# Gate biases added on the vector engine, normalisation by halves, and another order of layer 1's first projection

### What is the reference?

```python
def adaln(cond, w_ada, b_ada):
    m = jax.nn.silu(cond) @ w_ada + b_ada
    return jnp.split(m, 6, axis=-1)

def first_block(x, c, ctx, c_ctx, w_ada, b_ada, g_mix, g_ffn, w_in, ...):
    for l in range(DEPTH):                       # 2
        update_ctx = l < DEPTH - 1
        sh1, sc1, gt1, sh2, sc2, gt2 = [m[:, None, :] for m in adaln(c, w_ada[l], b_ada[l])]
        csh1, csc1, cgt1, csh2, csc2, cgt2 = adaln(c_ctx, w_ada[l], b_ada[l])
        h = rms_norm(x, g_mix[l]) * (1 + sc1) + sh1
        hc = rms_norm(ctx, g_mix[l]) * (1 + csc1) + csh1
        ...                                      # projections and attention from h and hc
        x = x + gt1 * (o @ w_out[l])
        x = x + gt2 * swiglu(rms_norm(x, g_ffn[l]) * (1 + sc2) + sh2, w_gate[l], w_up[l], w_down[l])
        if update_ctx:
            ...
            ctx = ctx + cgt1 * (oc @ w_out[l])
            ctx = ctx + cgt2 * swiglu(rms_norm(ctx, g_ffn[l]) * (1 + csc2) + csh2, w_gate[l], w_up[l], w_down[l])
    return rms_norm(x, g_final)

def hybrid_layer(x, norm_g, w_in, w_br_a, w_br_b, w_br_c, w_out, cos, sin):
    h = rmsnorm(x, norm_g)
    proj = h @ w_in
    ...                                          # three attention branches, gated and merged
    return x + merged @ w_out
```

### Which lines change?

The gates' bias is no longer added by matmuls into the block's PSUM bank. Two rows of `gates` (zeroed by GpSimd, then loaded by a broadcast transfer) hold it, and the vector engine adds it as it takes the block out. The closing two-column product of the other blocks goes too. The norms work on halves of 512 columns: squares with a sum each, the two sums added on GpSimd, scaling in two halves, and TensorE turns tile by tile and half by half. `row_order` sets the order of squares and scalings. For the context rows of the last feed-forward product of layer 0, the second addition goes from the vector engine to GpSimd. In layer 1's first projection block the second half's first group comes before the context stream is turned, and in a first gate/up product the context is turned after one more group.

```diff
@@ -230,6 +229,18 @@
                 return (4, 5, 6, 7)
             return (5, 6, 7, 2) if step == "norm1b" and l == 0 else (5, 6, 7, 3)
 
+        def row_order(step, l):
+
+            found = []
+            for a_, b_ in [X, C] if step == "norm1" or (step == "norm1b" and l == 0) else [X]:
+                if step == "norm1b" or (step, l) in (("norm2", 1), ("final", 1)):
+                    found.append([(a_, 0), (b_, 0), (a_, 1), (a_, None), (b_, 1), (b_, None)])
+                elif (step, l) == ("norm1", 1):
+                    found.append([(a_, 0), (a_, 1), (b_, 0), (a_, None), (b_, 1), (b_, None)])
+                else:
+                    found.append([(a_, 0), (a_, 1), (b_, 0), (b_, 1), (a_, None), (b_, None)])
+            return found
+
         def splits_beside(step, l):
 
             done = slot_of(ada_slots(l) - 1, *beside_slots(l)) // 2 + 1
...
@@ -658,25 +680,14 @@
                 n = ada_n[0]
                 at = n % 2 if at is None else at
                 o = bank(at)
-                gate = b // 2 in (2, 5)
                 for k in range(KC):
                     if k % 4 == 0:
                         arrive(unit[0] + k // 4)
                     mm = pe.matmul(o[32 * (k % 4):32 * (k % 4) + 32, :], csil[:, k, :],
                                    raw3(unit[0] + k // 4, 512)[:, k % 4, :],
-                                   start=(k < 4), stop=(k > 4), skip_group_check=True)
+                                   start=(k < 4), stop=(k >= 4), skip_group_check=True)
                     if k % 4 == 3:
                         mm.then_inc(ada_half, 1)
-                for x in range(4):
-
-                    r = 48 * la + 4 * b + x
-                    if gate:
-                        mm = pe.matmul(o[0:32, P * x:P * x + P], ident[0:96, r:r + 1].broadcast_to([96, 32]),
-                                       brows[:, :], start=False, stop=(x == 3), skip_group_check=True)
-                if not gate:
-                    mm = pe.matmul(o[0:32, 0:2], zrow[0:1, :], zrow[0:1, 0:2], start=False, stop=True,
-                                   skip_group_check=True)
-                mm.then_inc(ada_sum, 1)
                 freed[at] = (ada_row, c.next(ada_row))
                 unit[0] += 2
                 ada_n[0] += 1
...
@@ -726,15 +737,18 @@
 
             def turn_rows(s, banks):
 
-                pe.wait_ge(xn_ready, c.next(xn_ready, 2))
-                for kk in range(KC // 2):
-                    b = banks[kk]
-                    o = bank(b)
-                    for x in range(4):
-                        k, t = 2 * kk + x // 2, 2 * s + x % 2
-                        mm = pe.transpose(o[:, P * x:P * x + P], scr[:, t, P * k:P * k + P], ident[:, :])
-                    mm.then_inc(xnT_done, 1)
-                    freed[b] = (hT_ready, c.next(hT_ready))
+                for n in range(2):
+                    for kk in range(KC // 2):
+                        if kk % 2 == 0:
+                            pe.wait_ge(xn_ready, c.next(xn_ready))
+                        o = bank(banks[kk])
+                        for x in range(2):
+                            k = 2 * kk + x
+                            mm = pe.transpose(o[:, SEQ * x + P * n:SEQ * x + P * n + P],
+                                              scr[:, 2 * s + n, P * k:P * k + P], ident[:, :])
+                        if n == 1:
+                            mm.then_inc(xnT_done, 1)
+                            freed[banks[kk]] = (hT_ready, c.next(hT_ready))
 
             def norm(streams, step, l):
 
...
@@ -762,27 +776,32 @@
                     mm.then_inc(group_done, 1)
                     freed[b] = (free, c.next(free))
 
-            def wide(u, groups, w, free, between=None, ring=WIDE, fresh=False):
-
-                banks = []
-                for hf in range(2):
-                    have_parts(u + hf)
+            def wide(u, groups, w, free, between=None, ring=WIDE, fresh=None):
+
+                order = [(hf, n) for hf in range(2) for n in range(len(groups))]
+                if fresh == 1:
+                    order = [(0, 0), (0, 1), (1, 0), (0, 2), (0, 3), (1, 1), (1, 2), (1, 3)]
+                banks, arrived = [], 0
+                for hf, n in order:
+                    if hf == arrived:
+                        have_parts(u + hf)
+                        arrived += 1
                     hi, lo = parts(split_of[u + hf], w)
-                    for n, (lhs, c0, c1) in enumerate(groups):
-                        if hf == 0:
-                            banks.append(ring[pj[0] % len(ring)])
-                            pj[0] += 1
-                            if fresh and n == 1:
-                                second_stream()
-                            bank(banks[n])
-                        for k in range(4):
-                            rows_at(n // 2, 4 * hf + k, fresh and n % 2 == 0)
-                            mm = product(ps[banks[n]][:, 0:c1 - c0], lhs(4 * hf + k), (hi[:, k, c0:c1], lo[:, k, c0:c1]),
-                                         hf == 0 and k == 0, hf == 1 and k == 3)
-                        if hf == 1:
-                            mm.then_inc(group_done, 1)
-                            freed[banks[n]] = (free, c.next(free))
+                    lhs, c0, c1 = groups[n]
                     if hf == 0:
+                        banks.append(ring[pj[0] % len(ring)])
+                        pj[0] += 1
+                        if (fresh, n) in ((0, 1), (1, 2)):
+                            second_stream()
+                        bank(banks[n])
+                    for k in range(4):
+                        rows_at(n // 2, 4 * hf + k, fresh is not None and n % 2 == 0)
+                        mm = product(ps[banks[n]][:, 0:c1 - c0], lhs(4 * hf + k), (hi[:, k, c0:c1], lo[:, k, c0:c1]),
+                                     hf == 0 and k == 0, hf == 1 and k == 3)
+                    if hf == 1:
+                        mm.then_inc(group_done, 1)
+                        freed[banks[n]] = (free, c.next(free))
+                    if (hf, n) == (0, len(groups) - 1):
                         mm.then_inc(half_used, 1)
                         if between:
                             between()
...
@@ -990,8 +1009,8 @@
                                                  (hTh[:, k, at], hTl[:, k, at]), k == 0, k == KC - 1)
                                 if s == nt // 2 - 1:
                                     mm.then_inc(gu_done, 1)
-                            if s == 0 and kind == 0:
-                                second_stream()
+                                if s == 0 and kind == 1 and f == 0:
+                                    second_stream()
 
                 def down(u, i, j):
 
...
-            rows_from = {t: (rows_loaded[t // 2], 16) for t in X + C}
-
-            def norm_rows(tiles):
-
-                for t in tiles:
-                    act.wait_ge(*rows_from[t])
-                    act.activation(scr[:, t, :], resid[:, t, :], ACT.Square, accum_out=ss[:, t:t + 1])\
-                        .then_inc(row_squares, 1)
+            rows_from = {t: [(rows_loaded[t // 2], 16)] * 2 for t in X + C}
+
+            def norm_rows(s, step, l):
+
+                for t, hf in row_order(step, l)[s]:
+                    if hf is not None:
+                        half = slice(512 * hf, 512 * hf + 512)
+                        act.wait_ge(*rows_from[t][hf])
+                        act.activation(scr[:, t, half], resid[:, t, half], ACT.Square, scale=D ** -0.5,
+                                       accum_out=ss[:, t, hf:hf + 1]).then_inc(row_squares, 1)
+                        continue
                     act.wait_ge(rstd_ready, c.next(rstd_ready))
-                    act.activation(scr[:, t, :], resid[:, t, :], ACT.Copy, scale=rstd[:, t:t + 1])\
-                        .then_inc(xn_ready, 1)
+                    for hf in range(2):
+                        half = slice(512 * hf, 512 * hf + 512)
+                        act.activation(scr[:, t, half], resid[:, t, half], ACT.Copy, scale=rstd[:, t:t + 1])\
+                            .then_inc(xn_ready, 1)
 
             n_split, n_used, passed = [0], [0], [1]
 
...
@@ -1461,11 +1485,17 @@
             def ada_take(la, b, at=None):
 
                 n = ada_n[0]
-                dve.wait_ge(ada_sum, c.next(ada_sum))
+                dve.wait_ge(ada_half, c.next(ada_half, 2))
                 if n >= 2:
                     dve.wait_ge(ada_spread_done, spread_at[n - 2])
                 spread_at.append((spread_at[-1] if spread_at else 0) + (2 if la == 0 and b // 2 in (2, 5) else 1))
-                own(dve.tensor_copy(adar[:, n % 2, :], ps[n % 2 if at is None else at]), ada_row)
+                o = ps[n % 2 if at is None else at]
+                if b // 2 in (2, 5):
+                    dve.wait_ge(bias_loaded, 32 * (la + 1))
```

(132 more changed lines are left out.)

3 lines of the change are left out of this document (1 added, 2 removed).

### What did one profiled run look like?

How to read it: one execution, slowest core, us unless ns; L and a number is a source line. 1 busy time by engine, 2 the same in 40 slices (tenths; PEclk the granted TensorE clock), 3 DMA queues, 4 the chain that set the end, 5 groups by cost and what they waited for, 6 DMA issues and landing times.

```text
span 1665.2 us, 23562 instructions
## 1 busy us (share of the span) xinstructions
PE 1554.7 (93%) x9394; PEld 1275.6 (77%) x9394; DVE 939.5 (56%) x1316; ACT 667.7 (40%) x979; POOL 302.7 (18%) x238
## 2 busy tenths in 40 slices
PE   5999989999999999799989999699999989999997
PEld 2774548888888888675679999588988868898886
DVE  2635543544544456735366767778734657874455
ACT  2434442522122212535444333444445544445553
POOL 0215530100000000216200000122135202203431
PEclk8899999999999999899989999899999999999999
DMA  8316762133332232328645555355524345463342
GB/s 341 126 51 216 258 184 76 54 98 102 101 98 80 99 102 76 102 76 295 161 129 189 188 176 178 120 179 165 175 90 127 127 137 185 131 199 102 103 146 81
DMA packets 168671, 234.19 MB, mean 141 GB/s; under 512 B 8928, under 2 KB 116480, under 8 KB 168448
## 3 DMA queue, kind: packets, MB, share of 16 engines
q1 hardware_dynamic: 168576, 232.86, 43.2%
HBM read 231.79 MB, written 1.05 MB: 140 GB/s over the span
## 4 chain that ended last, share of the span: by engine, by line
PE 80%; DVE 8%; ACT 6%; POOL 2%; DMA 2%; issue 2%; SPq 0%; POOLq 0%; DVEq 0%; ACTq 0%
PE psum L648 22%; PE psum L649 21%; PE psum L650 21%; PE psum L851 3%; PE psum L884 3%; DVE wl L1452 3%; PE psum L665 3%; PE psum L871 2%; DMA raw<-in_w_ada 2%; ACT wh L1143 2%; PE psum L856 1%; ACT scr L1130 1%; ACT scr L1127 1%; DVE roped L1627 1%; POOL rstd L1994 1%
## 5 line engine op out<-in xcount | busy, mean ns | idle before, releaser
L1452 DVE TENSOR_TENSOR wl<-raw,wh 128x2048 fp32r<-128x2048 f32 (+1 forms) x170 | 387.2, 2278 | 269.1 <-ACT wh L1342 151.0
L648 PE MATMUL psum<-hTh,wh 128*128 128x256 f32 (+1 forms) x1376 | 430.1, 313 | 10.6 <-DVE hTl L1523 4.1
L649 PE MATMUL psum<-hTl,wh 128*128 128x256 f32 (+1 forms) x1376 | 424.8, 309 | 0.0
L650 PE MATMUL psum<-hTh,wl 128*128 128x256 f32 (+1 forms) x1376 | 424.7, 309 | 0.0
L648 PEld LDWEIGHTS psum<-hTh,wh 128*128 128x128 f32 x1376 | 263.9, 192 | 28.6 <-issue 8.1
L649 PEld LDWEIGHTS psum<-hTl,wh 128*128 128x128 f32 x1376 | 264.3, 192 | 12.9
L650 PEld LDWEIGHTS psum<-hTh,wl 128*128 128x128 f32 x1376 | 264.1, 192 | 12.5
L1342 ACT ACTIVATE wh<-raw 128x2048 fp32r<-128x2048 f32 x62 | 118.8, 1917 | 364.5 <-PE psum L650 364.5
L1143 ACT ACTIVATE wh<-raw 128x2048 fp32r<-128x2048 f32 (+2 forms) x108 | 202.4, 1874 | 143.0 <-PE psum L650 131.6
L648 PE MATMUL psum<-wh,hTh 128*128 128x512 f32 (+3 forms) x576 | 223.0, 387 | 14.2 <-DVE hTl L1523 6.7
L2042 POOL TENSOR_SCALAR work<-work,share 128x256 f32<-128x256 f32 (+4 forms) x118 | 167.6, 1432 | 316.1 <-DVE share L1677 316.1
(11 more groups left out here) (161 smaller groups left out, 1817.1 us busy)
## 6 DMA issues: line engine op xcount, KB each, us to landing
raw<-in_w_in SPq DMA_DIRECT2D x54, 1024.0 KB, 4.9
raw<-in_w_ada SPq DMA_DIRECT2D x48, 1024.0 KB, 6.6
raw<-in_w_gate SPq DMA_DIRECT2D x22, 1024.0 KB, 5.1
raw<-in_w_up SPq DMA_DIRECT2D x22, 1024.0 KB, 5.2
raw<-in_w_down SPq DMA_DIRECT2D x22, 1024.0 KB, 4.8
raw<-in_w_in SPq DMA_DIRECT2D x16, 768.0 KB, 4.3
raw<-in_w_out SPq DMA_DIRECT2D x8, 1024.0 KB, 4.9
raw<-in_w_out SPq DMA_DIRECT2D x16, 384.0 KB, 6.8
```

What stands on the lines that cost most here:

```text
L648: pe.matmul(o, left[0], right[0], start=first, stop=False)
L649: pe.matmul(o, left[0], right[1], start=False, stop=False)
L650: return pe.matmul(o, left[1], right[0], start=False, stop=last)
L1452: dve.tensor_tensor(wl[:, w % SPLIT, 0:m], raw[:, u % RING, 0:m], wh[:, w % SPLIT, 0:m].bitcast(F32), ALU.subtract).then_inc(lo_ready, 1)
```

### How fast was the old version?

| what | us |
|---|---|
| measured, median of 3 (1661.96 to 1667.3) | 1662.5 |
| the profiled execution, by its own time | 1666.95 |
| its span in the trace | 1665.2 |
| PE busy, DVE busy, ACT busy, POOL busy over the span | 1554.7, 939.5, 667.7, 302.7 |
| PE busy in 120 to 225 us (attention, layer 0; transfer share 0.70) | 97.97 |
| PE busy in 745 to 822 us (attention, layer 1; transfer share 0.75) | 70.97 |
| L677 in 0 to 48 us (the head) | 1.01 |

### What did the forecast say?

TensorE was taken to bound both attention stretches. Gate biases 8 to 9 us, norms and output about 12, layer 1's first block 4: 24, less 2 for transfers, 22 us saved; 1640.5 us predicted, range 1631 to 1651.

### What happened to the run time?

The kernel needs nearly the same time, 0.34% less.

The changed kernel took 1658.97 us (median of 20 runs, 1654.47 to 1663.37) against 1664.85 us (20 runs, 1661.96 to 1669.34): a ratio of 0.9966, 95% interval [0.9956, 0.9975]. That is 5.9 us, where 22 to 24 us were forecast. Its profiled execution took 1658.98 us.

What follows compares the result with a forecast made beforehand.

Steps and rivals of the forecast that it cites:

- the gate biases: Both attention stretches: bias and closing products removed, 11.2 us of TensorE time, of which 8 to 9 us counted as saved.
- the norms: Squares, scalings and turning in halves: TensorE's idle time before turning shrinks; about 12 us, output included, after a cut.
- layer 1's first block: Two further groups fill part of TensorE's 7.72 us wait before the context rows are turned; 4 us counted.
- four norms: Single norms: less squaring behind the last eviction, turning after half a scaling; 2 us saved at each.
- the pair between the blocks: Pair of norms between the two blocks, worked in halves: 3 us saved.
- layer 1's first stream: Norm of layer 1's first stream, worked in halves: 1 us saved.
- The output: Work in halves at the kernel's output: 1.3 us saved.
- The rival forecast: Transfers absorb all removed matmuls, 22 tiles each pay 0.4 us more on ScalarE: about 1671 us; slower given 0.03.

### Why was the prediction wrong?

**The main cause.** The forecast expected 22 us, about 8 from the gate biases and 16 from the norms and layer 1's first block. The gate biases brought nearly all of what came: that part alone took 1660.2 us, the full change 1659.0 us, the kernel before 1664.5 to 1664.9 us. The norm part removed the wait that it aimed at, 36.4 us down to 21.4 us, and got 12.8 of those 15.0 us back as waits for the low parts (10.8 to 20.5 us) and for split weights (3.8 to 6.9 us). What was left went to a TensorE that needed longer for the same matmuls at its lower clock: 28.6 us for 25.2 us behind the norm of the second block's layer 1, 39.1 us for 36.5 us in the first block's layer 1, at its first projection. The largest piece that a run isolates is the tile-by-tile turning: with turning by banks the kernel took 1653.8 us, 5.2 us less.

**The gate biases: right mechanism, and a size that the runs cannot tell from the forecast.** The forecast removed 11.2 us of TensorE time in the attention stretches and counted 8 to 9 us. Alone, the part saved 4.3 us in the medians and 6.0 us by the ratio, between 3.2 and 8.8 us. In the traces it saved 6.5 us in the two stretches (123.6 to 120.5 us and 76.9 to 73.6 us) against an execution of the kernel before whose first stretch ran at full clock, and 10.2 us against the one that the forecast was read from, whose first stretch took 127.3 us with 6.8 us at the lower clock. The kernel with the part alone had 3.4 us at the lower clock there, so the 6.5 us are a low reading. Removing matmuls also exposed a wait: TensorE stood 2.7 us for ScalarE ahead of a Fourier product in the first stretch, 1.0 us in that execution of the kernel before, and the 3.4 us at the lower clock came right behind it.

**The norms: 2 us at each of four norms, 3 us at the pair between the blocks and 1 us at layer 1's first stream, the step that failed.** Measured in traces over the same products, full change against the execution of the kernel before whose first attention stretch ran at full clock: the pair of norms saved 2.5 us (38.2 to 35.7 us), near the forecast; the norm behind layer 0's attention cost 0.2 us (25.2 to 25.4 us), the one behind layer 1's attention 1.25 us (21.3 to 22.5 us), the one in the second block's layer 1 2.3 us (32.8 to 35.1 us); layer 1's first stream saved 0.7 us. At the first norm nothing can be told: the first attention stretch began at 118.9 us for 119.2 us, and at 118.6 us with the bias part alone. Two of these figures hold clock that the norms did not bring. With the bias part alone, its norms as before, the stage behind layer 1's attention took 22.7 us and the pair of norms 40.6 us, with more of the lower clock than the kernel before had there; so the loss of 1.25 us is not shown to be the norm's, and the gain at the pair is known to 2 or 3 us at best.

The forecast took a sooner start of the turning for a sooner end of the stage. The first products did start 1.6 to 1.7 us sooner at three of the four single norms, but the rows still pass ScalarE (3.0 to 3.8 us for eight copies) and the vector engine at their old pace, and turning tile by tile fills the first bank later, not sooner, when both tiles are ready: 1.29 us to ScalarE's first reading, 0.63 us by banks. Then the clock: behind the second block's norm the same 29 products took 26.3 us in place of 22.4 us, at a granted clock of 0.83 in place of 1.00 in their first 15 us. This is no accident of one execution: of these products' time 8.3 to 8.7 us were at the lower clock in each of the three profiled kernels with tile-by-tile turning, 0.9 and 1.2 us in the two with halves turned by banks, and none in the three executions with the old norms. Part of the 5.2 us won by bank-by-bank turning is clock as well: its six runs average 0.976, the twenty of the full change 0.974.

The Trainium skill, page "TensorE: Matmul & The Clock Gate", Part 1, says that the default state is throttled and that activity releases the throttle. The traces agree: the clock fell where the second block's norm left TensorE with short turns between idle stretches (0.48, 2.86 and 1.38 us), and the products behind them ran at a granted clock of 0.50, 1.2 GHz, until it rose 5 us into them.

**Layer 1's first block: 4 us forecast, 2.3 us lost.** The stage went from 49.3 to 51.6 us. The second of the two groups brought forward had to wait 2.58 us for its split weights, as the forecast had named; it then took 4.4 us for its 12 matmuls, most of them 0.43 us apart in place of 0.23 us, and the context rows were turned behind it. What the forecast left out is that the idle time comes back at other places and that matmuls move into time at the lower clock: TensorE stood 12.8 us before and 12.5 us after, and was busy 36.5 us before and 39.1 us after with the same matmuls. The loss needs the new order and the tile-by-tile turning together. With the old order alone put back the stage took 49.2 us and the kernel 1657.7 us; with the new order kept and turning by banks the stage took 49.9 us, and 49.9 us again with both put back, in a kernel of 1655.0 us, no better than the 1653.8 us with the turning alone. So a loss by the order itself is not settled: it is 1.3 us by one pair of medians, and a gain of 1.2 us by the other.

**The output: right.** 1.3 us forecast; from the last product to the end 9.6 us before and 8.5 us after, in every trace with the old and with the new norms.

**The rival forecast,** that transfers absorb all of the removed matmuls and the extra ScalarE work makes it slower, about 1671 us, did not occur: the removed matmuls gave their time back in both attention stretches, and ScalarE's added work was 7.0 us in all (674.7 us for 667.7 us), while its share of the chain of work that ended last fell from 6% to 4%.

**What stays open.** The clock differs from one execution to the next. A straight-line fit over 83 timed runs, with a level for each kernel, gives 0.85 us for each 0.001 of mean granted clock; at 0.974 the kernel before stands at 1665.4 us, the bias part alone at 1658.5, the full change at 1659.2 and bank-by-bank turning at 1655.9 us. By this the bias part is worth 7 us and turning by banks 3.3 us. The fit leaves out two runs, of 1660.6 and 1674.4 us, whose clock reads 0.928 and 0.926; with them the slope is 0.19 us and turning by banks is worth 4.6 us. And a fit does not separate the clock that a kernel brings on itself from the clock that it meets. Of the norm part, the halves, their order and GpSimd's additions were not run one by one.

### What carries over to other kernels?

A wait removed ahead of a pipeline of several engines is worth only what the last of them gives up: follow the sum of the bottleneck's waits (here 51.0 to 48.8 us), not the one wait that a change shortens (36.4 to 21.4 us). Follow its busy time for the same work too: a sum of 46.6 us came with 1659.0 us and one of 48.1 us with 1655.0 us. When work is cut into pieces, complete first the piece the next engine can start on, here a full bank and not a full tile. Before a stage's time is used as the base of a forecast, compare its granted clock with another execution: of the same kernel a stage took 127.3 us in one and 123.6 us in the other, 2.9 us of it the same matmuls at a lower clock.

### What was unexpected of the hardware?

GpSimd's root of 128x1 numbers takes 0.55 to 0.6 us, but 2.60 and 2.62 us when the vector engine's split of 128x2048 weights starts just before it. In the timeline before:

```profile
678.76 2.60 POOL L1994 TENSOR_TENSOR rstd<-ss,mhalf 128x1 f32<-128x1 f32 x1
```

The split runs from 678.66 to 680.95 us there, and from 669.84 to 672.13 us after, and the root ends 0.4 us behind it both times. The Trainium skill, page "GPSIMD Engine Reference", section "Specifications", says that GpSimd's SBUF interfaces are shared with VectorE and contend with its instructions that have two SBUF inputs. The traces agree: the split reads two such inputs, and the root behind it took 2.62 us, where the next root, behind the split, took 0.57 us. In layer 1's context norm it delays both versions alike, and it sits on the path to the context rows. The changed kernel meets it at two more context roots of layer 0, at 47.16 us (2.61 us) and at 292.74 us (2.62 us), where the kernel before took 0.55 and 1.00 us. TensorE did not stand for the rows of the second; whether the first cost anything is not shown.

The same gap in TensorE's work need not bring the same clock. At the start of the first attention stretch of the kernel before, both executions leave TensorE busy for 1.58 us of 3.50 us; then the clock falls in one and not in the other, with the same instructions:

```profile
120.50:124.00 3.50, 1.58 (x11) 0.53 (x13) 0.06 (x1) 3.23 (x5) 0.00 (x0) 1.00 0.00 0
124.00:127.40 3.40, 3.40 (x18) 0.97 (x11) 1.33 (x2) 1.45 (x4) 0.00 (x0) 0.50 0.21 22
```

```profile
120.50:124.00 3.50, 1.58 (x12) 0.61 (x14) 0.00 (x0) 3.35 (x5) 0.00 (x0) 1.00 0.00 0
124.00:127.40 3.40, 3.40 (x28) 1.49 (x28) 2.08 (x3) 1.45 (x4) 0.00 (x0) 1.00 0.34 67
```
